# First-layer norms: the sum of squares in four column groups of 32, then one product with ones

## The edit

`variance` no longer multiplies each tile of squares by the whole 128-column matrix. Product k takes 32 of its columns and writes the partitions 32(k mod 4) to 32(k mod 4)+31 of the same bank, so that each quarter of the bank ends with the sum of two tiles. A new ScalarE step copies the bank to SBUF (`keep_parts`), and a new TensorE step (`add_parts`) multiplies the copy by the whole matrix. Since each quarter holds 32 equal rows and the factor 1/1024 now comes in twice, `deviation` scales by 1024/32. `add_parts` stands one group of products after `variance` (half a GLU pair for chunk 0 of norm0).

```diff
@@ -935,8 +935,8 @@
     def __init__(self, S, name, n, pool_tiles):
         self.n, self.pool_tiles = n, pool_tiles
         (self.mean_done, self.centred, self.squared, self.var_done, self.std_ready, self.scaled, self.samples_ready,
-         self.h_ready, self.hi_ready, self.pool_low, self.dve_low) = (S(f"{name}_{step}") for step in (
-             "mean", "centred", "squared", "var", "std", "scaled", "samples", "h", "hi", "pool_low", "dve_low"))
+         self.h_ready, self.hi_ready, self.pool_low, self.dve_low, self.parts_done, self.parts_out) = (S(f"{name}_{step}") for step in (
+             "mean", "centred", "squared", "var", "std", "scaled", "samples", "h", "hi", "pool_low", "dve_low", "parts", "parts_out"))
 
     def work(self, m, i):
 
@@ -966,13 +966,24 @@
             pe.wait_ge(self.std_ready, i)
         work = self.work(m, i)
         for k in range(KT):
-            q = pe.matmul(m.ps[:, 7, 0:CH], m.ones[:], work[:, k, :], start=(k == 0), stop=(k == KT - 1))
-        q.then_inc(self.var_done, 1)
+            j = k % 4
+            q = pe.matmul(m.ps[j * 32:(j + 1) * 32, 7, 0:CH], m.ones[:, 0:32], work[:, k, :], start=(k < 4), stop=(k >= KT - 4))
+        q.then_inc(self.parts_done, 1)
+
+    def keep_parts(self, act, m, i):
+
+        act.wait_ge(self.parts_done, i + 1)
+        act.copy(m.xsum[:, chunk(i)], m.ps[:, 7, 0:CH]).then_inc(self.parts_out, 1)
+
+    def add_parts(self, pe, m, i):
+
+        pe.wait_ge(self.parts_out, i + 1)
+        pe.matmul(m.ps[:, 7, 0:CH], m.ones[:], m.xsum[:, chunk(i)], start=True, stop=True).then_inc(self.var_done, 1)
 
     def deviation(self, act, m, i):
 
         act.wait_ge(self.var_done, i + 1)
-        act.activation(m.xsum[:, chunk(i)], m.ps[:, 7, 0:CH], ACT.Sqrt, bias=m.eps[:]).then_inc(self.std_ready, 1)
+        act.activation(m.xsum[:, chunk(i)], m.ps[:, 7, 0:CH], ACT.Sqrt, bias=m.eps[:], scale=D / 32.0).then_inc(self.std_ready, 1)
 
     def scale(self, v, ch, m, i):
 
@@ -1276,6 +1287,7 @@
                     st.cut_hi(act, pairs[p][0] + 2, pair_done, p + 1)
             norm0.square(act, m, 0)
             sigmoid(21)
+            norm0.keep_parts(act, m, 0)
             norm0.deviation(act, m, 0)
             norm0.modulate(act, m, 0)
             st.cut_hi(act, W1, pair_done, glu_end[KT - 2])
@@ -1283,10 +1295,12 @@
             norm0.square(act, m, 1)
             sigmoid(23)
             st.cut_hi(act, W1 + 1, pair_done, glu_end[KT - 1])
+            norm0.keep_parts(act, m, 1)
             norm0.deviation(act, m, 1)
             norm0.modulate(act, m, 1)
             norm0.square(act, m, 2)
             squares(0, 0, 4)
+            norm0.keep_parts(act, m, 2)
             norm0.deviation(act, m, 2)
             norm0.modulate(act, m, 2)
             for e in range(TURNS):
@@ -1300,14 +1314,17 @@
                 if e < LAST:
                     st.cut_hi(act, W1 + 4 * e + 4, down_done, e * DOWN + DOWN // 2)
             norm1.square(act, m, 0)
+            norm1.keep_parts(act, m, 0)
             norm1.deviation(act, m, 0)
             norm1.modulate(act, m, 0)
             norm1.square(act, m, 1)
             st.cut_hi(act, KV0, down_done, LAST * DOWN + last_a)
+            norm1.keep_parts(act, m, 1)
             norm1.deviation(act, m, 1)
             st.cut_hi(act, KV0 + 1, down_done, TURNS * DOWN)
             norm1.modulate(act, m, 1)
             norm1.square(act, m, 2)
+            norm1.keep_parts(act, m, 2)
             norm1.deviation(act, m, 2)
             norm1.modulate(act, m, 2)
             held_by = {cut_of[n]: end[n] for n in cut_of}
@@ -1554,15 +1571,20 @@
             norm0.mean(pe, m, 0, glu_sums, pairs.index((KT - 1, 0)) + 1)
             glu(21)
             norm0.variance(pe, m, 0)
-            glu(22)
+            glu_half(22, 0)
+            norm0.add_parts(pe, m, 0)
+            glu_half(22, 1)
             norm0.mean(pe, m, 1, glu_sums, pairs.index((KT - 1, 1)) + 1)
             glu(23)
             norm0.variance(pe, m, 1)
             up(0, 0, 1)
+            norm0.add_parts(pe, m, 1)
             norm0.mean(pe, m, 2, glu_sums, len(pairs))
             up(0, 1, 4)
             norm0.variance(pe, m, 2)
-            up(0, 4, UP)
+            up(0, 4, 5)
+            norm0.add_parts(pe, m, 2)
+            up(0, 5, UP)
             down(0, 0, DOWN)
             for e in range(1, LAST):
                 up(e, 0, UP)
@@ -1572,16 +1594,22 @@
             norm1.mean(pe, m, 0, mlp_sums, KT)
             down(LAST, 10, 14)
             norm1.variance(pe, m, 0)
-            down(LAST, 14, 18)
+            down(LAST, 14, 15)
+            norm1.add_parts(pe, m, 0)
+            down(LAST, 15, 18)
             norm1.mean(pe, m, 1, mlp_sums, 2 * KT)
             down(LAST, 18, 22)
             norm1.variance(pe, m, 1)
-            down(LAST, 22, DOWN)
+            down(LAST, 22, 23)
+            norm1.add_parts(pe, m, 1)
+            down(LAST, 23, DOWN)
             project(0, 1)
             norm1.mean(pe, m, 2, mlp_sums, 3 * KT)
             project(1, 4)
             norm1.variance(pe, m, 2)
-            project(4, len(groups))
+            project(4, 5)
+            norm1.add_parts(pe, m, 2)
+            project(5, len(groups))
 
 
 def backwards(x):
```

## The program it belongs to

```python
def _layer_norm(x, g, b):
    xf = x.astype(jnp.float32)
    mu = jnp.mean(xf, -1, keepdims=True)
    var = jnp.mean(jnp.square(xf - mu), -1, keepdims=True)
    return ((xf - mu) * lax.rsqrt(var + LN_EPS) * g + b).astype(x.dtype)

# in _trunk, first layer
x = _layer_norm(ALPHA * x + (1.0 + gate_m) * out, p['ln_g'][layer, 0], p['ln_b'][layer, 0])
h = x * (1.0 + scale_f) + shift_f
hid = jnp.square(jax.nn.relu(h @ p['mlp_w1'][layer]))
x = _layer_norm(ALPHA * x + (1.0 + gate_f) * (hid @ p['mlp_w2'][layer]),
                p['ln_g'][layer, 1], p['ln_b'][layer, 1])
```

## Where the time went without the edit

| | |
|---|---|
| median of 3 runs | 1914.75 us (1913.52 to 1921.28) |
| the profiled execution's own time | 1920.29 us |
| its span, slowest core | 1918.3 us (cores: 1896.9 to 1918.3) |
| PE busy | 1736.7 us (91%) |
| DVE, ACT, POOL busy | 718.6, 402.1, 600.6 us |
| norm0 on the timeline | about 629 to 708 us |
| norm1 on the timeline | about 1380 to 1462 us |

### Profiler output for the unedited kernel

The page is one execution under the profiler, slowest core; times in us unless marked ns, Lnnn a source line. Parts: engine busy times, 40 slices in busy tenths (PEclk is TensorE's granted clock), DMA queues, the critical chain, the costliest instruction groups (busy, mean ns, idle before and its releaser), DMA issues. The chain is left out here.

```text
span 1918.3 us, 26605 instructions; the slowest of 8 cores (1896.9 to 1918.3 us)
## 1 busy us (share of the span) xinstructions
PE 1736.7 (91%) x11377; PEld 1559.5 (81%) x11377; DVE 718.6 (37%) x1326; ACT 402.1 (21%) x608; POOL 600.6 (31%) x593
## 2 busy tenths in 40 slices
PE   5669898886999999999999999999989999487997
PEld 1536555555999889999999999999989999357997
DVE  7556566751211545141323232222274111382202
ACT  1112322222211451213021212122142000051000
POOL 2066665540233333424242323233531010320000
PEclk9679999997999999999999999999999999788998
DMA  9075676746111002111112111111111121535990
GB/s 236 7 209 161 180 192 193 187 112 174 42 53 45 23 23 67 44 45 45 45 45 66 45 44 45 44 45 44 45 44 31 32 82 45 137 89 172 270 323 15
DMA packets 168232, 179.60 MB, mean 94 GB/s; under 512 B 11553, under 2 KB 151393, under 8 KB 168116
## 3 DMA queue, kind: packets, MB, share of 16 engines
q1 hardware_dynamic: 165380, 170.47, 30.6%
q0 software_dynamic: 2384, 7.21, 1.5%
q10 hardware_dynamic: 352, 0.23, 0.0%
HBM read 171.84 MB, written 1.84 MB: 91 GB/s over the span
## 5 line engine op out<-in xcount | busy, mean ns | idle before, releaser
L903 PE MATMUL ps<-hhi,first_whi 128*128 128x344 f32 x1344 | 436.2, 325 | 9.9 <-DVE pair L1326 3.6
L905 PE MATMUL ps<-hlo,first_whi 128*128 128x344 f32 x1344 | 432.2, 322 | 0.0
L904 PE MATMUL ps<-hhi,first_wlo 128*128 128x344 f32 x1344 | 432.1, 322 | 0.0
L888 POOL TENSOR_TENSOR first_wlo<-first_wraw,first_whi 128x2048 fp32r<-128x2048 f32 x47 | 216.9, 4614 | 431.4 <-ACT first_whi L882 431.4
L903 PEld LDWEIGHTS ps<-hhi,first_whi 128*128 128x128 f32 x1344 | 255.4, 190 | 12.1 <-issue 8.7
L904 PEld LDWEIGHTS ps<-hhi,first_wlo 128*128 128x128 f32 x1344 | 255.2, 190 | 0.9 <-issue 0.2
L905 PEld LDWEIGHTS ps<-hlo,first_whi 128*128 128x128 f32 x1344 | 255.2, 190 | 0.0
L903 PE MATMUL ps<-kk,first_whi 128*128 128x344 f32 x768 | 247.1, 322 | 1.7 <-POOL first_wlo L888 1.1
L905 PE MATMUL ps<-kk,first_whi 128*128 128x344 f32 x768 | 245.5, 320 | 0.0
L904 PE MATMUL ps<-kk,first_wlo 128*128 128x344 f32 x768 | 244.3, 318 | 0.0
L882 ACT CAST first_whi<-first_wraw 128x2048 fp32r<-128x2048 f32 x48 | 91.5, 1905 | 413.8 <-PE ps L905 322.9
(11 more groups left out here) (415 smaller groups left out, 2325.4 us busy)
## 6 DMA issues: line engine op xcount, KB each, us to landing
wada<-w_ada_in SPq DMA_DIRECT2D x48, 1024.0 KB, 7.5
first_wraw<-mlp_w_in SPq DMA_DIRECT2D x32, 1024.0 KB, 5.4
e_raw<-mlp_w_in SPq DMA_DIRECT2D x32, 1024.0 KB, 19.4
wada<-w_ada_kv_in SPq DMA_DIRECT2D x8, 1024.0 KB, 5.6
first_wraw<-w_kv_in SPq DMA_DIRECT2D x8, 1024.0 KB, 6.5
xnat<-x_prompt_in SPq DMA_DIRECT2D x8, 512.0 KB, 5.7
tz<-low SPq DMA_DIRECT2D x64, 64.0 KB, 2.8
first_wraw<-ssm_w_glu_a_in SPq DMA_DIRECT2D x8, 512.0 KB, 4.2
```

The lines of the kernel that those rows point to most:

```text
L888: pool.tensor_tensor(self.lo[:, n % 2], self.raw[:, slot % 2], self.hi[:, n % 2].bitcast(F32), ALU.subtract).then_inc(self.lo_ready, 1)
L903: pe.matmul(out, lhs[0], rhs[0], start=first, stop=False)
L904: pe.matmul(out, lhs[1], rhs[0], start=False, stop=False)
L905: return pe.matmul(out, lhs[0], rhs[1], start=False, stop=last)
```

## Expected

TensorE was taken to bound both places, with gaps set by the chain from squares to low parts; +3 us in norm0, 0 in norm1 and +1 to +3 us for the clock were summed to +4 us: 1918.5 us, range 1911 to 1933.

## Measured

About level: a run takes 0.42% more time than it did.

The changed kernel took 1924.24 us (median of 19 runs, 1918.94 to 2001.0) against 1917.52 us for the kernel before in the same comparison (19 runs). The ratio is 1.0042, 95% interval 1.0031 to 1.0052: about 8 us slower. In this comparison the kernel before stood at 1917.52 us and not at the 1914.75 us of the earlier three runs, so the ratio is the better measure. A few executions are disturbed, with the cores of half the chip at a lower granted clock (2001.0 us is one); the medians are of all executions, the ratios and intervals of the undisturbed ones alone, so a ratio need not equal the quotient of two medians. The profiled cores span 1911.7 to 1920.6 us.

What follows compares the result with a forecast made beforehand.

Steps and rivals of the forecast that it cites:

- The column groups run side by side: Squares' products of each chunk: 16 instructions take the time of four, about 1.2 us, plus 0.6 us for the added product.
- The rival forecast: Column groups run one after another, root 4.3 us later per norm0 chunk, 2.5 to 4 in norm1; about 1934 us; chance 0.26.
- The saved time of TensorE is lost to waits: In all six chunks, TensorE's relief of about 2.8 us each, 17 us in all, becomes longer waits at the same places.
- norm0 is 3 us longer, by three delays of 1 us: In each of norm0's chunks the root comes about 1 us later, 5.5 us instead of 4.6; together +3 us.
- The third delay: In norm0's last chunk, the root about 1 us later, behind the groups' products, one whole group and the added product.
- norm1's roots come out even: In norm1 the first two chunks' root comes about 1 us earlier and the last gives it back: 0.
- The clock costs 1 to 3 us: Longer gaps keep TensorE's clock low for longer (0.65 after the gap of 3.5 us): another +1 to +3 us.
- The total: Whole kernel: +4 us in all, 1918.5 us; chance 0.68 of staying within 0.5%.

## Afterwards

### Why the prediction was right in its result, and which terms were off

The main cause: between the products of the squares and the root of each chunk's variance the change puts a copy on ScalarE, one more group of products and an added product, and the chain behind the root (inverse, scaling, modulation, rounding, low part) is what TensorE waits for. So a later root is a later end, and TensorE's saved time only makes its waits longer. The kernel became about 8 us slower, 0.42% (interval 0.31 to 0.52%). With the eighth of the full products alone moved one group later, and no column groups at all, the kernel took 1942.27 us, ratio 1.0108 (1.0061 to 1.0155): the same work, some 21 us slower. With the added product directly behind the partial ones instead, the two norms were 12.5 us shorter than in the changed kernel. From the root of norm0's last chunk to TensorE's return 17.39 to 17.44 us pass in the kernel before, in the changed one and in both of these, and from that of norm1 16.25 us in all four.

- **The column groups run side by side: right.** Forecast 1.2 us for the 16 instructions of a chunk's eight products, measured 1.37 us at full clock, where they took 4.79. The rival forecast, that they run one after another and cost 1934 us, did not come about (4.3 us for each chunk of norm0 and 2.5 to 4 us for each of norm1 would add up to 20 to 25 us, a little more than it said).
- **The saved time of TensorE is lost to waits: right.** It was put at 17 us. With 2.9 us of needless products put back behind the added product in each of the six chunks, the ratio to the kernel before was 1.0038 (1.0015 to 1.0062) instead of 1.0042. The longest waits of norm0 took it up in full: 7.28 us became 4.40, 6.13 became 3.22.
- **norm0 is 3 us longer, by three delays of 1 us: right sum within 1 us, wrong parts.** The root came later by 1.15, 0.53 and 2.21 us, 3.9 in all, and norm0 is 3.8 us longer on the core in the profile. That the sum fits is partly luck, as one part is half the forecast and another twice. The third delay was mis-sized: I counted only TensorE's group, but the new copy also queues on ScalarE behind four groups of the hidden layer. It ran at 694.06 us, though the partial products (1.50 us from 688.54) were done about 4 us earlier. The root had stood behind the same queue before the change, 5.51 us after the first product; now the copy starts at 5.52 us, and with the added product directly behind the partial ones the root was still 2.05 us late.
- **norm1's roots come out even: right within 1 us.** The forecast was about 1 us earlier for the first two chunks and as much later for the last. The root of the first chunk came 0.75 us earlier (4.07 us against 4.82 after the first product) and that of the last 1.11 us later (5.94 us against 4.83). TensorE's wait ahead of the next mean grew from 1.03 to 2.90 us all the same, as it had less to do meanwhile. Without what the clock did behind the last wait, norm1 is 0.66 us longer: TensorE came back 74.52 us after the first product against 73.86.
- **The clock costs 1 to 3 us: right in size (2.8 us on that core), but not where the sum read it.** It was to come from norm0, from a row with a granted clock of 0.65 behind a wait of 3.5 us. Behind norm0's last wait the clock was as low before as after (0.77 in the 7.5 us after 2.94 us of waiting, 0.78 after 6.13 us), and the stretch from there to the end of norm0 took 18.3 us in both. The cost is in norm1, behind a wait that the change made 5.0 instead of 1.2 us long: the next 10.5 us had a granted clock of 0.70 and 49 products, before the change 1.00 and 67, and the stretch to the end of norm1 took 18.20 instead of 15.41 us. With needless products that cut this wait to 2.1 us it took 15.41 us again. On three of the eight cores the clock cost 1.3 us there, and norm0 was 1.7 to 1.9 us longer than on the others.
- **The total: mis-sized.** +4 us was forecast, about +8 measured; the time of 1924.24 us lies in the stated 1911 to 1933. The terms as written (3 us, 0, and 1 to 3 us for the clock) add up to 4 to 6 us, and the sum took the lowest. Of the missing 4 us some 1.8 are the clock (2.8 us against the 1 counted), 0.8 norm0, 0.7 norm1 and 0.8 lie outside the two norms.

Was the change worth having in another place? With the added product directly behind the partial ones the kernel took 1915.14 us, ratio 0.9991 (0.9962 to 1.0021), not distinguishable from the kernel before, while the two norms are 5.3 us shorter in the trace. Whether those 5 us are a gain of the whole kernel stays open. With the needless products put in there as well the ratio was 0.9993 (0.9975 to 1.0011). The gain fell short in norm0: only 1.1 us of the 5.3 were gained there, since in chunk 1 VectorE's multiplication took 6.17 us instead of 3.03 beside a GpSimd instruction, and in chunk 2 the copy stood behind ScalarE's queue.

### What to carry to other kernels

Where an engine already waits for the result of a step, price a change of that step by when its result comes, not by how long the engine is busy: here 3.4 us less work for the squares of each chunk (2.8 us with the added product) lost to a result 0.5 to 2.2 us later in four of the six chunks. If a partial result has to go through another engine, compare the short stall (0.56 us here) with the whole group of products placed to hide it (24 products, 3.7 us at full clock), and look at what that engine has queued where the copy stands. Read beforehand the granted clock behind each wait that the change will lengthen: where it is 1.00, as behind the 1.2 us here, a longer wait can cost a second time (0.70 behind 5.0 us); where it is already low, it cost nothing more (0.77 behind 2.9 us, 0.78 behind 6.1 us). And when a term of the sum is a range, carry its middle into the sum.

### What the runs showed of the hardware that was not expected

- Needless work made a stretch shorter. With 2.9 us of extra products behind each added product, norm1 took 89.0 to 90.3 us instead of 91.3 to 92.7 on the eight cores. Of TensorE's two clock levels, 1.2 and 2.4 GHz, it was granted a mix, 0.70 of full speed, over the 10.5 us after its 5.0 us of idleness, and did 49 products; with 2.08 us of idleness instead, on core 1, the same stretch had 1.00 and 67 products:

```profile
1467.60:1478.10 10.50, 10.47 (x67) 10.50 (x68) 8.35 (x13) 1.91 (x1) 0.60 (x1) 1.00 0.00 1
```

The Trainium skill, TensorE: Matmul & The Clock Gate, part 1, says that the clock is throttled by default and that activity releases it. These rows agree: 1.00 where the gap was filled, 0.70 where it was not.

- VectorE was held up by GpSimd. In the kernel with the added product directly behind the partial ones, where the root came 3.1 us earlier, VectorE's multiplication over 2752 columns started while GpSimd's weight cut (2048 columns) was running and took 6.17 us; in the kernel before it started 0.17 us before the end of that cut, in the changed one behind it, and took 3.0 us in both. The long one ended 2.9 us after GpSimd's instruction, about its own length, as if it had begun only then. GpSimd's took 4.58 us, its usual time (median 4.6 us). An earlier result bought nothing there: the products of the squares of chunk 2 started 23.23 us after those of chunk 1, against 23.22 us before.
